# One reduction for both maps' maxima in a pair of attention maps

## The chip, the cores and the metric

The kernel runs on one core of a Trainium2 chip. The metric is the device time of one execution in microseconds (us), the median of several runs. Of the core's engines five matter here: TensorE (PE in the profile, PEld its weight loads), VectorE (DVE), ScalarE (ACT), GpSimd (POOL) and SyncE (SP), which issues most transfers. Each engine works through its own list of instructions in order, and they meet at semaphores.

## The reference, cut to what is computed

The reference is a small network: a first block (a state-space branch beside a windowed attention with sinks, then a mixture of experts) and a second block of two layers, whose token mixer has two full attentions, one of them a difference of two softmaxes. Everything is f32. The change touches the softmax of all three attentions:

```python
def windowed_attention(q, k, v, k_ctx, v_ctx, sinks):
    ...
    s_loc = jnp.where(valid[None, :, None, None], s_loc, -jnp.inf)
    s_ctx = jnp.einsum('bnqhgd,bkhd->bnhgqk', qb, k_ctx, preferred_element_type=f32) * scale
    ...
    p = softmax_with_sink(jnp.concatenate([s_loc, s_ctx], axis=-1), sink)

def _diff_attention(dq, dk, dv, lam):
    s = jnp.einsum('bqhjd,bkhjd->bhjqk', dq, dk).astype(jnp.float32) * ATTN_SCALE
    p = jax.nn.softmax(s, axis=-1)
    a = (p[:, :, 0] - lam * p[:, :, 1]).astype(dv.dtype)
    return jnp.einsum('bhqk,bkhe->bqhe', a, dv)

def _gqa_attention(gq, gk, gv):
    s = jnp.einsum('bqhgd,bkhd->bhgqk', gq, gk).astype(jnp.float32) * ATTN_SCALE
    p = jax.nn.softmax(s, axis=-1).astype(gv.dtype)
    return jnp.einsum('bhgqk,bkhd->bqhgd', p, gv)
```

## The kernel before

All attentions go through one function, `attention_phase`. It is called three times: `window` (first block), `attention0` and `attention1` (the two layers). Its work is a list of pairs. A pair is a tile of 128 queries with two score maps, i = 0 and 1: the two maps that are subtracted (a differenced pair, `diff`), or two query heads (an undifferenced pair). The number of keys of a pair is 512 or 640 in the window, with a column more for the sink. In the layers it is 256 for the context's queries (layer 0 only, 16 pairs) and 768 for the latent ones (32 pairs a layer: for each of four query tiles four differenced pairs and then four undifferenced ones).

Both score maps of pair p lie side by side in three banks of PSUM, the other three banks hold those of pair p+1 or p-1, and the last two (`flat_t`) take whatever is being turned. A pair passes through these steps, each by its line in the kernel before:

- `score` (TensorE, L1306): both maps' scores.
- `mask` (VectorE, window only, L1408 and L1413): sink column and mask.
- `peak` (VectorE, L1423): the negated maximum of a map along the keys, to `shift`. Two instructions a pair, and both wait for both maps' scores.
- `exponential` (ScalarE, L1369): the exponential of a map with its sum. Both wait until both maxima are there.
- `inverse` (VectorE, L1432), and in a differenced pair the ratio (L1435) and the mixture of the two maps (L1438).
- `transpose` (TensorE, L1324, called the turning below): 128x128 pieces of a map into `flat_t`; once in a differenced pair, twice in an undifferenced one. Behind the last comes the inverse, spread over a tile (POOL L1397, TensorE L1328).
- `copy_turned`: the turned map from PSUM to `prob_t`. ScalarE copies it (L1377). Where an undifferenced pair has more than 512 keys (`split`), ScalarE copies the first 512 columns and VectorE the rest (L1447).
- `values` (TensorE, L1344) and `scale` (VectorE, L1452): the product with the values, and its scaling.

The order is written out by hand, as a software pipeline in which iteration p works on four pairs at once. TensorE's list in iteration p is: the turning of map 0 of pair p-2 (if undifferenced), scores of p, the other turning of p-2, values of p-3. VectorE's list is in the last loop of the function below, and ScalarE's and GpSimd's are in theirs. A turning waits until the copies of the one before it have emptied `flat_t`: `pt_act` counts those of ScalarE, `pt_dve` those of VectorE. Scores of pair p wait for the exponentials of pair p-2, which used the same banks.

Of the kernel before, what the change touches and what calls it, by code (L numbers as in the profile page):

```python
# [18 lines left out]
ALU = mybir.AluOpType  # L19
ACT = mybir.ActivationFunctionType  # L20
AX = mybir.AxisListType
# [1184 lines left out]
def attention_phase(core, name, pairs, masked=None, neg_lambda=None):  # L1206
# [12 lines left out]
    nc, ps = core.nc, core.ps  # L1219
    sink = 0 if masked is None else 1  # L1220
    N = len(pairs)
# [6 lines left out]
    with core.phase(name) as ph:  # L1228
        prob = ph.sb("prob", [P, 4, T + 8])
        prob_t = ph.sb("prob_t", [P, 4, T + P])  # L1230
        shift = ph.sb("shift", [P, 4])
# [12 lines left out]
        def both_maps(p):  # L1244
            flat = ps[:, 3 * (p % 2):3 * (p % 2) + 3, :].rearrange("p b n -> p (b n)")
            return flat.rearrange("p (i n) -> p i n", i=2)

        def scores(p, i):
            flat = ps[:, 3 * (p % 2):3 * (p % 2) + 3, :].rearrange("p b n -> p (b n)")
            return flat[:, i * T:(i + 1) * T]  # L1250
# [3 lines left out]
        def acc(p):  # L1254

            return ps[:, 3 * (p % 2) + 2, 0:P]

        def factor(p):
            b, keys = 2 * (p % 2) + sides[p] - 1, pairs[p]["keys"]
            return prob_t[:, b, keys:keys + P]  # L1260

        def turned(p, i):

            return pairs[p]["keys"] + (P if i == sides[p] - 1 else 0)

        def turn(p, i):

            return turns[p] - sides[p] + i + 1
# [5 lines left out]
        def columns(p):  # L1274
            return pairs[p]["keys"] + sink
# [11 lines left out]
        @block.sync  # L1287
        def _(sp):
            core.stream.load(sp)
# [71 lines left out]
        @block.scalar  # L1361
        def _(act):
            def exponential(p, i):
                n, b = columns(p), 2 * (p % 2) + i
                act.wait_ge(peak_ready, 2 * p + 2)
                if p >= 2:
                    act.wait_ge(t_done, turns[p - 2])
                    act.wait_ge(inv_ready, p - 1)
                nc.scalar.activation(prob[:, b, 0:n], scores(p, i)[:, 0:n], ACT.Exp, bias=shift[:, b:b + 1],  # L1369
                                     accum_out=sums[:, b:b + 1]).then_inc(p_ready, 1)  # L1370

            def copy_turned(p, i):
                n = 512 if split[p] else turned(p, i)
                act.wait_ge(t_done, turn(p, i))
                if p >= 2:
                    act.wait_ge(o_done, turns[p - 2])
                nc.scalar.activation(prob_t[:, 2 * (p % 2) + i, 0:n], flat_t[:, 0:n], ACT.Copy) \  # L1377
                    .then_inc(pt_act, 1)

            for p in range(1, N + 2):  # L1380
                if p - 1 < N:
                    exponential(p - 1, 0)
                if 0 <= p - 2 and sides[p - 2] == 2:
                    copy_turned(p - 2, 0)
                if p - 1 < N:
                    exponential(p - 1, 1)
                if 0 <= p - 2:
                    copy_turned(p - 2, sides[p - 2] - 1)
# [13 lines left out]
        @block.vector  # L1402
        def _(dve):
            def mask(p):
                pr, keys = pairs[p], pairs[p]["keys"]
                for done in s_done:
                    dve.wait_ge(done, p + 1)
                nc.vector.tensor_copy(both_maps(p)[:, :, keys:keys + 1],  # L1408
                                      core.row[:, pr["sink"]:pr["sink"] + 2].unsqueeze(2)).then_inc(sink_set, 1)
                at, tile, n = pr["masked"]  # L1410
                part = both_maps(p).rearrange("p i (t k) -> p i t k", k=P)[:, :, at:at + 2 * n - 1:2, :]
                hidden = masked[:, pr["tile"], :].rearrange("p (t k) -> p t k", k=P)[:, tile:tile + 2 * n - 1:2, :]
                nc.vector.tensor_tensor(part, part, hidden.unsqueeze(1).broadcast_to([P, 2, n, P]), ALU.add) \  # L1413
                    .then_inc(keys_masked, 1)

            def peak(p, i):
                b = 2 * (p % 2) + i
                if sink:
                    dve.wait_ge(sink_set, p + 1)
                    dve.wait_ge(keys_masked, p + 1)  # L1420
                for done in s_done:
                    dve.wait_ge(done, p + 1)
                nc.vector.tensor_reduce(shift[:, b:b + 1], scores(p, i)[:, 0:columns(p)], AX.X, ALU.max,  # L1423
                                        negate=True).then_inc(peak_ready, 1)

            def inverse(p):

                keys, b, r = pairs[p]["keys"], 2 * (p % 2), p % 2
                dve.wait_ge(p_ready, 2 * p + 2)
                if p >= 2:  # L1430
                    dve.wait_ge(spread_ready, p - 1)
                nc.vector.reciprocal(inv[:, b:b + 2], sums[:, b:b + 2]).then_inc(inv_ready, 1)  # L1432
                if pairs[p]["diff"]:
                    dve.wait_ge(inv_ready, p + 1)
                    nc.vector.tensor_scalar(ratio[:, r:r + 1], inv[:, b + 1:b + 2], sums[:, b:b + 1], neg_lambda,  # L1435
                                            ALU.mult, ALU.mult).then_inc(ratio_ready, 1)
                    dve.wait_ge(ratio_ready, mixes[p])
                    nc.vector.scalar_tensor_tensor(prob[:, b, 0:keys], prob[:, b + 1, 0:keys], ratio[:, r:r + 1],  # L1438
                                                   prob[:, b, 0:keys], ALU.mult, ALU.add).then_inc(mixed, 1)

            def copy_turned(p, i):
                if split[p]:
                    dve.wait_ge(t_done, turn(p, i))
                    if p >= 2:
                        dve.wait_ge(o_done, turns[p - 2])
                    n = turned(p, i)
                    nc.vector.tensor_copy(prob_t[:, 2 * (p % 2) + i, 512:n], flat_t[:, 512:n]) \  # L1447
                        .then_inc(pt_dve, 1)

            def scale(p):  # L1450
                dve.wait_ge(o_done, turns[p])
                nc.vector.tensor_tensor(pairs[p]["out"], acc(p), factor(p), ALU.mult).then_inc(o_out, 1)  # L1452

            for p in range(N + 3):
                if 0 <= p - 2 < N and sides[p - 2] == 2:
                    copy_turned(p - 2, 0)
                if p < N:
                    if sink:
                        mask(p)
                    peak(p, 0)  # L1460
                if 0 <= p - 2 < N and sides[p - 2] == 2:
                    copy_turned(p - 2, 1)
                if p < N:
                    peak(p, 1)
                if p >= 3:
                    scale(p - 3)
                if 0 <= p - 1 < N:
                    inverse(p - 1)
# [2851 lines left out]
```

## Time and profile before

| | |
|---|---|
| median of 3 runs | 3977.87 us (3971.72 to 3980.1) |
| the profiled execution's own time | 3978.67 us |
| its span, first to last instruction | 3976.8 us |
| TensorE busy | 3739.0 us (94%) |
| VectorE busy | 1873.2 us (47%) |
| ScalarE busy | 828.5 us (21%) |
| all instructions of line 1423 on VectorE | 130.5 us in the two layers and 23.3 us in the window |

The times of all rows come from one profiled execution, of 3978.67 us. Engine shares are averages over the whole program; the attention stages take some 60 us of it (window) and some 180 and 150 us (layers 0 and 1).

### The profile page before, as it was taken

Reading aid. Unit: us, or ns where it says so; the run is one execution under the profiler, and the core shown is the slowest. Engines: PE = TensorE matmul, PEld = TensorE weight load, DVE = VectorE, ACT = ScalarE, POOL = GpSimd, SP = SyncE. Lnnn points to the kernel's source line nnn. Section 1 sums busy time; section 2 is a strip of 40 time slices with the busy share of each in tenths; the row PEclk is TensorE's granted clock in tenths of the full one; section 3 lists DMA queues with packets and bytes.
Section 4 is the critical chain, followed back from the end, with each engine's and each line's share of the span. In section 5 each row is a group of like instructions: output and inputs, shape, how many; then the busy total and the mean of one; then the engine's idle time right before and its main releaser. Section 6 shows DMA issues by size and latency. Waiting matters only on the chain. (4 is left out here: it accounts for less than half of the span.)

```text
span 3976.8 us, 47932 instructions
## 1 busy us (share of the span) xinstructions
PE 3739.0 (94%) x18304; PEld 2560.6 (64%) x18304; DVE 1873.2 (47%) x3526; ACT 828.5 (21%) x1685; POOL 1010.2 (25%) x876
## 2 busy tenths in 40 slices
PE   8987779999899999999999999999999999999998
PEld 6875545555475577555555555555887777778887
DVE  4366332222412276787544557655225655143445
ACT  3124111111201265111213000001214611230001
POOL 1301200000023211223332222232152034443443
PEclk9988889999999999999999999999999999999999
DMA  5410399999511100222220322321111012212221
GB/s 220 191 49 17 154 355 394 396 392 393 236 48 53 48 2 11 80 85 79 93 93 32 117 106 106 112 100 53 48 64 33 12 64 77 92 64 96 85 85 53
DMA packets 72446, 476.18 MB, mean 120 GB/s; under 512 B 8288, under 2 KB 9696, under 8 KB 18976
## 3 DMA queue, kind: packets, MB, share of 16 engines
q1 hardware_dynamic: 69008, 462.40, 31.1%
q0 software_dynamic: 2640, 8.65, 0.8%
q8 instruction: 148, 2.42, 0.3%
q10 hardware_dynamic: 576, 2.10, 0.1%
q14 instruction: 74, 0.61, 0.0%
HBM read 468.92 MB, written 4.19 MB: 119 GB/s over the span
## 5 line engine op out<-in xcount | busy, mean ns | idle before, releaser
L1027 PE MATMUL ps<-projected,weight_ring 128*128 128x384 f32 (+1 forms) x672 | 245.8, 521 | 0.0
L3541 PE MATMUL ps<-projected,weight_ring 128*128 128x384 f32 (+1 forms) x768 | 223.0, 434 | 1.2 <-DVE mlp_u L3740 0.7
L2438 DVE SCALAR_TENSOR_TENSOR sb_x_all<-ps,sb_modulation_ada,sb_x_all 128x512 f32<-128x512 f32 x144 | 106.5, 750 | 245.3 <-PE ps L2274 215.8
L1027 PEld LDWEIGHTS ps<-projected,weight_ring 128*128 128x128 f32 x672 | 127.7, 190 | 106.1 <-issue 45.9
L3541 PEld LDWEIGHTS ps<-projected,weight_ring 128*128 128x128 f32 x768 | 144.8, 190 | 62.5 <-issue 3.0
L3541 PE MATMUL ps<-projected,mlp_weight_sums 128*128 128x384 f32 x480 | 165.8, 488 | 0.0
L2961 DVE SCALAR_TENSOR_TENSOR projected<-projected,sb_vectors 128x497 f32<-128x497 f32 (+26 forms) x270 | 157.8, 649 | 1.6
L3541 PE MATMUL ps<-h2b,weight_ring 128*128 128x384 f32 (+1 forms) x512 | 152.4, 442 | 6.5 <-ACT h2b L940 6.5
L2821 PE MATMUL ps<-projected,gate_sums 128*128 128x384 f32 (+1 forms) x512 | 150.7, 438 | 5.0 <-POOL gate_sums L3101 5.0
L2110 POOL DMA_INDIRECT h<-tokens,own_tokens x31 | 31.1, 1003 | 488.1 <-PE ps L2245 429.3
L1423 DVE TENSOR_REDUCE attention_shift<-ps 128x1 f32<-128x768 f32 (+1 forms) x160 | 130.5, 844 | 47.6 <-PE ps L1306 47.4
L2821 PE MATMUL ps<-h2b,weight_ring 128*128 128x384 f32 (+1 forms) x512 | 150.4, 437 | 2.0 <-PEq L258 2.0
L420 DVE SCALAR_TENSOR_TENSOR mlp_mod_products<-weight_ring,sb_silu_c,mlp_mod_products 128x256 f32<-128x256 f32 x280 | 150.5, 607 | 0.0
L2821 PE MATMUL ps<-h2b,gate_sums 128*128 128x384 f32 (+1 forms) x512 | 149.7, 435 | 0.6 <-POOL gate_sums L3098 0.4
L3525 POOL TENSOR_TENSOR mlp_weight_sums<-weight_ring 128x512 f32<-128x512 f32 x30 | 42.4, 1412 | 414.2 <-DMA weight_ring<-w_stream 345.0
L3416 DVE TENSOR_TENSOR projected<-ps,projected 128x384 f32<-128x384 f32 (+1 forms) x72 | 35.3, 490 | 237.7 <-PE ps L3321 237.7
L2799 POOL TENSOR_TENSOR merged<-merged,gates_sigmoid 128x768 f32<-128x768 f32 (+1 forms) x44 | 67.1, 1536 | 282.3 <-DVE gates_sigmoid L3027 282.3
L1369 ACT ACTIVATE attention_prob<-ps,attention_shift 128x768 f32<-128x768 f32 (+1 forms) x160 | 129.3, 813 | 34.7 <-DVE attention_shift L1423 34.5
L2261 PE MATMUL ps<-expert_weights,experts_x_turned 128*64 128x256 f32 x944 | 129.1, 381 | 1.9 <-DVE experts_x_turned L2430 1.9
L2337 PE MATMUL ps<-expert_weights,experts_hidden_turned 128*64 128x512 f32 x528 | 123.5, 609 | 7.6 <-DMA expert_weights<-w_moe 4.7
L3541 PEld LDWEIGHTS ps<-projected,mlp_weight_sums 128*128 128x128 f32 x480 | 90.6, 191 | 60.8 <-issue 0.8
L3541 PEld LDWEIGHTS ps<-h2b,weight_ring 128*128 128x128 f32 x512 | 97.6, 193 | 48.6 <-issue 11.3
(666 smaller groups left out, 7686.5 us busy)
## 6 DMA issues: line engine op xcount, KB each, us to landing
weight_ring<-w_stream SPq DMA_DIRECT2D x217, 1024.0 KB, 5.0
expert_weights<-w_moe SPq DMA_DIRECT2D x125, 1024.0 KB, 23.3
weight_ring<-w_moe SPq DMA_DIRECT2D x40, 1024.0 KB, 23.7
h2b<-w_moe SPq DMA_DIRECT2D x33, 1024.0 KB, 22.5
weight_ring<-w_stream SPq DMA_DIRECT2D x16, 512.0 KB, 3.7
weight_ring<-w_stream SPq DMA_DIRECT2D x16, 384.0 KB, 3.3
sb_x_all<-xT SPq DMA_DIRECT2D x4, 768.0 KB, 6.8
tokens<-h_tokens ACTq DMA_DIRECT2D x4, 512.0 KB, 9.4
```

What stands on the lines that cost most here:

```text
L420: ins = self.core.nc.vector.scalar_tensor_tensor(acc, w[:, k, :], c, acc, ALU.mult, ALU.add)
L1027: ins = nc.tensor.matmul(core.ps[:, 2 * slot + half, 0:n], w_of(k), h_of(k)[:, a:a + n], start=(first and k == 0), stop=(last and k == chu ...
L1369: nc.scalar.activation(prob[:, b, 0:n], scores(p, i)[:, 0:n], ACT.Exp, bias=shift[:, b:b + 1], accum_out=sums[:, b:b + 1]).then_inc(p_read ...
L1423: nc.vector.tensor_reduce(shift[:, b:b + 1], scores(p, i)[:, 0:columns(p)], AX.X, ALU.max, negate=True).then_inc(peak_ready, 1)
L2261: ins = nc.tensor.matmul(out[OWN * j:OWN * (j + 1), :], x_t[:, k, :], w[j][:, k, :], start=(k == 0), stop=(k == KD - 1), skip_group_check= ...
L2337: ins = nc.tensor.matmul(down[OWN * r:OWN * (r + 1), :], hid_t[:, k % 2, OWN * (k // 2):OWN * (k // 2 + 1)], w[j][:, k, :], start=(k == 0) ...
L2438: v.scalar_tensor_tensor(core.x[:, k, NCTX:T], ps[:, bank, :], core.mods["ada"][:, 40 + k, 1:2], core.x[:, k, NCTX:T], ALU.mult, ALU.add). ...
L2799: nc.gpsimd.tensor_tensor(mm, mm, sig[:, r, :], ALU.add).then_inc(added, 1)
L2821: ins = nc.tensor.matmul(acc, wq[:, k, :], bq[:, k, :], start=(first and k == 0), stop=(last and k == 3), skip_group_check=True)
L2961: ins = nc.vector.scalar_tensor_tensor(pr[:, acc + c, lo:hi], pr[:, val + c, lo + d:hi + d], w, pr[:, acc + c, lo:hi], ALU.mult, ALU.add)
L3525: pool_op.tensor_tensor(s[:, 0], q.a21(w), q.a22(w), ALU.add).then_inc(s_ready, 1)
L3541: ins = nc.tensor.matmul(acc, wq[:, k, :], bq[:, k, :], start=(first and k == 0), stop=(last and k == 3), skip_group_check=True)
```

## The change

The two reductions of a pair become one, over both maps, with two results for each of the 128 queries. It counts `peak_ready` up by one a pair instead of two, and the exponentials wait accordingly. In VectorE's order the copy of the second turned map of pair p-2, which stood between the two reductions, now stands behind the one.

```diff
             def exponential(p, i):
                 n, b = columns(p), 2 * (p % 2) + i
-                act.wait_ge(peak_ready, 2 * p + 2)
+                act.wait_ge(peak_ready, p + 1)
...
-            def peak(p, i):
-                b = 2 * (p % 2) + i
+            def peaks(p):
+                b = 2 * (p % 2)
                 if sink:
                     dve.wait_ge(sink_set, p + 1)
                     dve.wait_ge(keys_masked, p + 1)
                 for done in s_done:
                     dve.wait_ge(done, p + 1)
-                nc.vector.tensor_reduce(shift[:, b:b + 1], scores(p, i)[:, 0:columns(p)], AX.X, ALU.max,
+                nc.vector.tensor_reduce(shift[:, b:b + 2], both_maps(p)[:, :, 0:columns(p)], AX.X, ALU.max,
                                         negate=True).then_inc(peak_ready, 1)
...
                 if p < N:
                     if sink:
                         mask(p)
-                    peak(p, 0)
+                    peaks(p)
                 if 0 <= p - 2 < N and sides[p - 2] == 2:
                     copy_turned(p - 2, 1)
-                if p < N:
-                    peak(p, 1)
                 if p >= 3:
                     scale(p - 3)
```

VectorE's list in a layer, at the last undifferenced pairs of a group with 768 keys; before:

```order
L1447 COPY attention_prob_t<-ps 128x256
L1423 TENSOR_REDUCE attention_shift<-ps 128x1
L1447 COPY attention_prob_t<-ps 128x384
L1423 TENSOR_REDUCE attention_shift<-ps 128x1
L1452 TENSOR_TENSOR projected<-ps,attention_prob_t 128x128
L1432 RECIPROCAL attention_inverse<-attention_sums 128x2
```

The same place after (a reduction is listed by what it writes):

```order
L1447 COPY attention_prob_t<-ps 128x256
L1423 TENSOR_REDUCE attention_shift<-ps 128x2
L1447 COPY attention_prob_t<-ps 128x384
L1452 TENSOR_TENSOR projected<-ps,attention_prob_t 128x128
L1432 RECIPROCAL attention_inverse<-attention_sums 128x2
```

The copy of 384 columns (256 of the second turned map, and the 128 of the spread inverse) has one reduction of both maps ahead of it where it had that of one map, and none behind it.

VectorE's list in the window, at a pair with 512 keys behind one with 640 two iterations earlier; before:

```order
L1447 COPY window_prob_t<-ps 128x128
L1408 COPY ps<-sb_rows 128x2
L1413 TENSOR_TENSOR ps<-ps,window_mask 128x2x128
L1423 TENSOR_REDUCE window_shift<-ps 128x1
L1447 COPY window_prob_t<-ps 128x256
L1423 TENSOR_REDUCE window_shift<-ps 128x1
L1452 TENSOR_TENSOR mixed<-ps,window_prob_t 128x128
```

The same place after:

```order
L1447 COPY window_prob_t<-ps 128x128
L1408 COPY ps<-sb_rows 128x2
L1413 TENSOR_TENSOR ps<-ps,window_mask 128x2x128
L1423 TENSOR_REDUCE window_shift<-ps 128x2
L1447 COPY window_prob_t<-ps 128x256
L1452 TENSOR_TENSOR mixed<-ps,window_prob_t 128x128
```

Here too the copy of the second turned map moves behind the maxima of both maps. In differenced pairs, in pairs with 256 keys, and where the earlier pair has 512, nothing stood between the two reductions. The lists of TensorE, ScalarE and GpSimd keep their order.

## Rows read from the trace of the kernel before

**Rows 1.** Busy time by engine in the window stage and in layer 0's 768-key pairs.

```profile
core 0: us, PE busy (x) PEld busy (x) DVE busy (x) ACT busy (x) POOL busy (x), PEclk, DMA share, GB/s
336.00:400.00 64.00, 57.84 (x570) 44.70 (x568) 41.85 (x110) 42.63 (x96) 6.38 (x16) 0.98 0.01 2
1430.00:1557.00 127.00, 121.28 (x1146) 101.30 (x1146) 90.65 (x172) 81.14 (x157) 11.56 (x29) 1.00 0.01 1
```

**Rows 2.** Line 1423, durations in ns: minimum, median, maximum, and forms.

```profile
L1423 DVE TENSOR_REDUCE attention_shift<-ps x160: 411/948/959, 1379.5 to 3162.4; 128x1 f32<-128x768 f32 x128, 128x1 f32<-128x256 f32 x32
L1423 DVE TENSOR_REDUCE window_shift<-ps x32: 679/753/825, 336.8 to 393.6; 128x1 f32<-128x513 f32 x16, 128x1 f32<-128x641 f32 x16
```

**Rows 3.** Waits in layer 0, 1415 to 1554 us: total, times, longest.

```profile
ACT attention_prob L1369 <- DVE attention_shift L1423: 14.6, 16, 1.0
...
PEld ps L1324 <- issue: 6.5, 23, 0.3
...
PEld ps L1324 <- ACT attention_prob L1369: 1.5, 2, 1.1
```

**Rows 4.** Timeline of undifferenced pairs: start us, duration us, engine, line, [idle before].

```profile
1483.01 0.96 DVE L1423 TENSOR_REDUCE attention_shift<-ps 128x1 f32<-128x768 f32 x1 [1.18 <-PE ps L1306]
...
1483.88 0.55 DVE L1447 COPY attention_prob_t<-ps 128x384 f32<-128x384 f32 x1
...
1485.17 0.64 PEld L1324 LDWEIGHTS ps<-sb_constants,attention_prob 128*128 128x128 f32 x6 [0.17 <-issue]
...
1485.33 0.90 ACT L1369 ACTIVATE attention_prob<-ps,attention_shift 128x768 f32<-128x768 f32 x1 [0.91 <-DVE attention_shift L1423]
...
1487.68 0.96 DVE L1423 TENSOR_REDUCE attention_shift<-ps 128x1 f32<-128x768 f32 x1 [1.18 <-PE ps L1306]
```

**Rows 5.** Timeline of differenced pairs of the same layer.

```profile
1465.03 1.82 DVE L1423 TENSOR_REDUCE attention_shift<-ps 128x1 f32<-128x768 f32 x2
1465.17 0.64 PEld L1324 LDWEIGHTS ps<-sb_constants,attention_prob 128*128 128x128 f32 x6 [0.71 <-DVE attention_prob L1438]
...
1465.99 1.50 PE L1344 MATMUL ps<-attention_prob_t,dv 128*128 128x128 f32 x12
...
1467.53 0.29 DVE L1452 TENSOR_TENSOR projected<-ps,attention_prob_t 128x128 f32<-128x128 f32 x1 [0.68 <-PE ps L1344]
...
1468.24 1.02 DVE L1438 SCALAR_TENSOR_TENSOR attention_prob<-attention_prob,attention_ratio 128x768 f32<-128x768 f32 x1
...
1469.31 0.64 PEld L1324 LDWEIGHTS ps<-sb_constants,attention_prob 128*128 128x128 f32 x6 [0.71 <-DVE attention_prob L1438]
```

**Rows 6.** Timeline: VectorE on 512 elements of PSUM, in pieces and whole.

```profile
384.49 0.69 DVE L1413 TENSOR_TENSOR ps<-ps,window_mask 128x512 f32<-128x512 f32 x1
...
1565.35 0.69 DVE L2707 COPY spectral_grouped<-ps 128x512 f32<-128x512 f32 x1 [1.94 <-PE ps L2628]
```

**Rows 7.** Timeline: the first exponential of layer 1.

```profile
3030.25 0.90 ACT L1369 ACTIVATE attention_prob<-ps,attention_shift 128x768 f32<-128x768 f32 x1 [4.52 <-DVE attention_shift L1423]
```

**Rows 8.** Waits in the window stage, 336 to 400 us.

```profile
PEld ps L1324 <- ACT window_prob L1369: 6.6, 7, 1.5
```

**Rows 9.** Timeline at the first undifferenced pair of a group.

```profile
1473.93 0.96 DVE L1423 TENSOR_REDUCE attention_shift<-ps 128x1 f32<-128x768 f32 x1 [1.18 <-PE ps L1306]
...
1474.54 1.50 PE L1344 MATMUL ps<-attention_prob_t,dv 128*128 128x128 f32 x12
...
1475.77 0.69 PEld L1324 LDWEIGHTS ps<-sb_constants,attention_prob 128*128 128x128 f32 x6
```

**Rows 10.** Timeline of the window at two copies between maxima.

```profile
377.23 0.69 DVE L1423 TENSOR_REDUCE window_shift<-ps 128x1 f32<-128x513 f32 x1
...
377.84 0.41 DVE L1447 COPY window_prob_t<-ps 128x256 f32<-128x256 f32 x1
...
378.53 0.53 PEld L1324 LDWEIGHTS ps<-sb_constants,window_prob 128*128 128x128 f32 x5 [0.17 <-issue]
...
381.09 0.69 DVE L1423 TENSOR_REDUCE window_shift<-ps 128x1 f32<-128x513 f32 x1
...
382.34 0.42 PEld L1324 LDWEIGHTS ps<-sb_constants,window_prob 128*128 128x128 f32 x4 [0.17 <-issue]
```

## The prediction

> **What bounds the kernel now.** I first took the stretches by engine [rows 1]. In the window stage TensorE is busy for 57.84 of 64.00 us, in layer 0's pairs over all keys for 121.28 of 127.00 us. VectorE has 90.65 us in the same 127, so it is no throughput bound: what a VectorE edit is worth depends on which waits of TensorE hang on it. Next I looked at the maxima themselves, line 1423 [rows 2]: 128 instructions of 768 columns, 32 of 256, 16 of 513 and 16 of 641, two a pair: 96 pairs in the two layers and 16 in the window.
>
> Then who waits, in layer 0 [rows 3]. ScalarE's exponentials wait for the maxima 16 times, 14.6 us in all, and this is the wait that the edit appears to aim at. TensorE, however, waits at the turning (line 1324) for ScalarE's exponentials only twice, 1.5 us; 23 of its gaps there are "issue", 6.5 us, released by nothing visible. So TensorE paces the undifferenced pairs, and the exponentials have room. In the timeline of such pairs [rows 4] the maxima of two successive pairs begin at 1483.01 and 1487.68, a period of 4.67 us, and the gap of TensorE ahead of its turning at 1485.17 is 0.17 us of issue.
>
> Differenced pairs go round another loop [rows 5]. The values end at 1465.99 + 1.50 = 1467.49, the scaling starts at 1467.53, the mixture at 1468.24, and the next turning at 1469.31, 0.05 us after the mixture's end at 1469.26. The maxima (1465.03 to 1466.85) lie beside this, and VectorE then idles 0.68 us. They are not on the loop.
>
> **The change, part by part.** *The fused maximum.* Two reduces of 768 behind each other take 1.82 us [rows 5]. A reduce of 256 takes 0.411 us and one of 768 takes 0.948 [rows 2]: 0.537 us for 512 elements, or 1.049 ns each. Twice 768 in one instruction is then 0.96 + 768 x 1.049 ns = 1.76 us, a saving of some 0.06 us; for 513 and 641 columns it is as much, and about 0.07 on average. The trace has no reduce that makes two results. The floor is this per-element rate, and the ceiling is 1.82, nothing saved. I take 1.76, because cutting an access into pieces costs nothing in the nearest rows [rows 6]: the mask addition takes 512 elements of PSUM in four pieces in 0.69 us, and a plain copy of 512 in one piece also takes 0.69.
>
> The saving is worth something only where TensorE waits for exponentials: at the opening of each of three stages, where the first exponential waits for the maxima [rows 7], and at window pairs without a VectorE copy between the maxima, where the turning waits for ScalarE 7 times [rows 8]. I count 12 pairs of openings and 6 window pairs: 18 x 0.07 = **-1.3 us**. At the other pairs it only lengthens idle time.
>
> The Trainium skill, "VectorE: DVE Perf Modes", section "The DRAIN you can't avoid", says that a next VectorE instruction doesn't start until the one before has left the pipe. The trace differs: the copy starts 0.87 us after a reduce of 0.96 [rows 4]. By that rule the copy below would start 0.09 us later at each of 26 places, and the sum would be 2.3 us higher.
>
> *The moved copy.* The two maxima of an undifferenced pair p had the copy of pair p-2's second turned map between them; now it stands behind both. Nobody but TensorE waits for that copy: the next turning, of map 0 of pair p-1, writes the two PSUM banks that it empties, and behind that turning, in TensorE's queue, stand the next scores, the second turning and the values. The next maxima wait for those scores, so a delay here is not recovered.
>
> Steady state [rows 4]: maxima start at 1483.01, the copy at 1483.88 and it ends at 1484.43; TensorE gets to the turning at 1485.17, so that it now has 0.74 us to spare, 2.16 after the maxima. After the change the copy starts 1.76 - 0.09 = 1.67 after the maxima (0.09 is the overlap of successive instructions, 0.96 less 0.87). It takes 0.55, and TensorE resumes 0.05 later (the gap from the mixture to the turning [rows 5]): 1.67 + 0.55 + 0.05 = 2.27. That is **0.11 us late**.
>
> First undifferenced pair of a group [rows 9]: the values ahead of that turning belong to a differenced pair, and TensorE comes to it at 1475.77, 1.84 after the maxima at 1473.93. The copy's 2.27 makes this **0.43 us late**.
>
> Counts: each layer has four groups (four query tiles) of four differenced and four undifferenced pairs with 768 keys. A group has one late place of the second kind and two of the first. The copy of the fourth pair delays nothing, because the next turning waits for the mixture in any case. In the last group of a layer there are no maxima ahead of the later copies, and the turning behind it is followed by waits for ScalarE: I leave both its small ones out. That is 8 x 0.43 = 3.4 and 12 x 0.11 = 1.3 us.
>
> Window: eight of sixteen pairs have 640 keys and so a VectorE copy; six of them have maxima ahead of it and turnings behind it that matter. A fused 513 takes 0.69 + 513 x 1.049 ns = 1.23; less the overlap of 0.08, with the copy's 0.41 and 0.05 it is 1.61. TensorE came after 1.30 (377.23 to 378.53) and 1.25 (381.09 to 382.34) [rows 10]: 0.31 and 0.36 late, three of each, **2.0 us**.
>
> *ScalarE's wait* is for the same event as before (both maxima), so no wait is added. In undifferenced pairs the exponentials start about 0.5 us earlier, into room that TensorE doesn't use; in the steady rows the first one starts at 1485.33, behind the second maximum. The copies are not made longer, and no DMA or queue is touched.
>
> **Sum**: 3.4 + 1.3 + 2.0 - 1.3 = +5.4 us. Against the profiled execution's own 3978.67 us this is 3984.1; the median of the runs shown, 3977.87, lies 0.8 lower, so 3983.3 on its scale. 0.2%, about what a measurement of this kernel can tell from no change, is 8.0 us.
>
> **Rivals.** *The exponentials are the true pace* (faster). If the issue gaps of TensorE hide waits for ScalarE, every pair gains its 0.07 us (112 x 0.07 = 7.8, to 3970), and the 28 pairs with a copy between their maxima gain its half microsecond as well (another 13, to 3957). For it: 14.6 us of ScalarE's waits for maxima in layer 0. Against: TensorE named ScalarE at only two turnings there. It decides if more than about 0.11 us per steady pair is gained ahead of TensorE. Chance 0.09.
>
> The Trainium skill, same page, section on the TRN2 errata, puts VectorE at 120 cycles plus one per element from PSUM, so a merged instruction saves 0.125 us; this speaks for that rival. It would make 14 us of 112 pairs, but the rows of two reduces in 1.82 us show that the pair costs less than two single times already.
>
> *The late copy is absorbed*: the margin of 0.11 us is thin, and the 0.17 us issue gap ahead of the turning could cover it; the 0.43 would have to vanish too, if TensorE came late there anyway. Then only the savings stay: -1.3, 3977. For it: 0.11 is less than 0.17. Against: before the change the gap was there with all semaphores long up. With the steady places alone absorbed it is +4.1, still my forecast. Chance 0.17.
>
> *Larger*: the fused instruction saves nothing (0.06 more at 26 places, 1.6, and the 1.3 of savings gone), and TensorE's 0.17 gap comes behind the wait rather than in it (0.12 x 26 = 3.1). Either gives +8 to +9, both +11.4: 3986 to 3989. For it: no row shows TensorE waiting for this copy. Chance 0.20, nearly all slower by over 0.2%.
>
> **Numbers.** My forecast (+3 to +8 us, 3981 to 3986) has 0.54. The range reaches from the absorbed case to the larger one, 3977 to 3990, and leaves out the faster rival and a tail above. Slower by over 0.2% is the larger rival and the edge of mine, 0.24; faster is the first rival, 0.09; the rest, 0.67, is within 0.2%.
>
> **What would show it.** Half the instructions on line 1423, of 1.76 us for 768 keys; undifferenced pairs with a period near 4.78 instead of 4.67 and TensorE's turning released by VectorE's copy 2.27 us after the maxima; differenced pairs unchanged at the 4.14 from turning to turning (1465.17 to 1469.31 [rows 5]). I am wrong if steady undifferenced pairs get shorter (the first rival), if the turning still comes 2.16 and 1.84 after the maxima (the second), or if the fused instruction takes 1.82 or more.

## The result and the profile after

The changed kernel takes 3985.52 us (median of 20 runs, 3977.22 to 3990.84), the kernel before, beside it, 3977.82 us (20 runs, 3968.53 to 3985.18). The ratio is 1.0017, with a 95% interval of 1.0011 to 1.0023: slower by 7.7 us, a loss that many runs resolve. The forecast was 3983.3 us. The loss lies within the 0.2% (8.0 us) of the forecast's middle class, but only just.

The page of after: span, instructions, and VectorE's and TensorE's busy time, share and count.

```profile
span 3986.5 us, 47724 instructions
...
PE 3741.1 (94%) x18304; PEld 2563.7 (64%) x18304; DVE 1868.4 (47%) x3430; ACT 831.6 (21%) x1685; POOL 1011.4 (25%) x876
```

VectorE has 4.8 us less work than before (1873.2), and the program is still longer. The instructions of line 1423, against [rows 2]:

```profile
L1423 DVE TENSOR_REDUCE attention_shift<-ps x80: 683/1750/1758, 1386.2 to 3169.0; 128x2 f32<-128x1536 f32 x64, 128x2 f32<-128x512 f32 x16
L1423 DVE TENSOR_REDUCE window_shift<-ps x16: 1225/1360/1493, 342.8 to 401.2; 128x2 f32<-128x1026 f32 x8, 128x2 f32<-128x1282 f32 x8
```

There are 96 instructions where 192 were, and 1.75 us for two maps of 768 keys.

The timeline of undifferenced pairs of layer 0, against [rows 4] and [rows 9]: the first three lines are the first such pair of a group, the next three the steady state.

```profile
1481.16 1.76 DVE L1423 TENSOR_REDUCE attention_shift<-ps 128x2 f32<-128x1536 f32 x1 [1.18 <-PE ps L1306]
...
1482.84 0.55 DVE L1447 COPY attention_prob_t<-ps 128x384 f32<-128x384 f32 x1
...
1483.50 0.64 PEld L1324 LDWEIGHTS ps<-sb_constants,attention_prob 128*128 128x128 f32 x6 [0.42 <-issue]
1483.53 0.84 PE L1324 MATMUL ps<-sb_constants,attention_prob 128*128 128x128 f32 x6 [0.26 <-DVE attention_prob_t L1447]
...
1486.02 1.76 DVE L1423 TENSOR_REDUCE attention_shift<-ps 128x2 f32<-128x1536 f32 x1 [1.17 <-PE ps L1306]
...
1487.69 0.55 DVE L1447 COPY attention_prob_t<-ps 128x384 f32<-128x384 f32 x1
...
1488.35 0.64 PEld L1324 LDWEIGHTS ps<-sb_constants,attention_prob 128*128 128x128 f32 x6 [0.35 <-issue]
...
1490.87 1.76 DVE L1423 TENSOR_REDUCE attention_shift<-ps 128x2 f32<-128x1536 f32 x1 [1.18 <-PE ps L1306]
```

The copy starts 1.68 us after the maxima, ends at 1483.39 and at 1488.24, and each time the turning follows 0.11 us behind it. The turning is 2.34 and 2.33 us behind the maxima, where it was 1.84 in the first pair of a group and 2.16 in the steady state. From maxima to maxima the steady period is now 4.85 us; it was 4.67. The period behind the first maxima is 4.86 us (1481.16 to 1486.02); it was 4.40, from 1473.93 [rows 9] to this line of before:

```profile
1478.33 0.96 DVE L1423 TENSOR_REDUCE attention_shift<-ps 128x1 f32<-128x768 f32 x1 [1.18 <-PE ps L1306]
```

So of the 0.50 us that the first turning is late, about 0.05 is made up before the next maxima. The trace itself names VectorE's copy as the releaser, at the matmuls of 1483.53; the weight loads in front of them call the same wait "issue".

The differenced pairs between two turnings, against [rows 5]:

```profile
1472.40 0.64 PEld L1324 LDWEIGHTS ps<-sb_constants,attention_prob 128*128 128x128 f32 x6 [0.71 <-DVE attention_prob L1438]
...
1475.48 1.02 DVE L1438 SCALAR_TENSOR_TENSOR attention_prob<-attention_prob,attention_ratio 128x768 f32<-128x768 f32 x1
1476.55 0.64 PEld L1324 LDWEIGHTS ps<-sb_constants,attention_prob 128*128 128x128 f32 x6 [0.71 <-DVE attention_prob L1438]
```

The period is 4.15 us where it was 4.14, and TensorE still resumes 0.05 us behind the mixture. The window, against [rows 10]:

```profile
372.78 1.23 DVE L1423 TENSOR_REDUCE window_shift<-ps 128x2 f32<-128x1026 f32 x1
...
373.93 0.41 DVE L1447 COPY window_prob_t<-ps 128x256 f32<-128x256 f32 x1
...
374.45 0.42 PEld L1324 LDWEIGHTS ps<-sb_constants,window_prob 128*128 128x128 f32 x4 [0.59 <-issue]
```

The turning is 1.67 us behind the maxima, where 1.25 and 1.30 were read before. The waits in layer 0, against [rows 3], over the same pairs, which stand 6.6 us later in this trace (1421.6 to 1560.6 us):

```profile
PEld ps L1324 <- issue: 9.4, 27, 0.4
...
ACT attention_prob L1369 <- DVE attention_shift L1423: 7.0, 16, 0.9
...
PEld ps L1324 <- ACT attention_prob L1369: 0.4, 1, 0.4
```

ScalarE's wait for the maxima fell from 14.6 to 7.0 us, the wait that one would have aimed at. TensorE's issue gaps rose from 6.5 to 9.4.

To place the loss, I took the starts of the scalings (line 1452, one a pair), which mark the pairs off. Before and then after, by stage (count, durations in ns, first and last start):

```profile
L1452 DVE TENSOR_TENSOR mixed<-ps,window_prob_t x16: 279/280/292, 348.0 to 402.0; 128x128 f32<-128x128 f32 x16
L1452 DVE TENSOR_TENSOR projected<-ps,attention_prob_t x48: 278/291/293, 1386.3 to 1560.1; 128x128 f32<-128x128 f32 x48
L1452 DVE TENSOR_TENSOR projected<-ps,attention_prob_t x32: 278/291/293, 3040.9 to 3172.7; 128x128 f32<-128x128 f32 x32
```

```profile
L1452 DVE TENSOR_TENSOR mixed<-ps,window_prob_t x16: 277/279/292, 353.9 to 410.7; 128x128 f32<-128x128 f32 x16
L1452 DVE TENSOR_TENSOR projected<-ps,attention_prob_t x48: 279/291/293, 1392.9 to 1569.4; 128x128 f32<-128x128 f32 x48
L1452 DVE TENSOR_TENSOR projected<-ps,attention_prob_t x32: 290/292/292, 3046.1 to 3180.7; 128x128 f32<-128x128 f32 x32
```

From first to last scaling the stages took 54.0, 173.8 and 131.8 us, and now take 56.8, 176.5 and 134.6. To the hundredth, in the timeline, that is +2.82, +2.74 and +2.79, in all +8.35 us (called the **stage sum** below). Pair by pair, a group of a layer loses 0.50, 0.18 and 0.18 us at three successive pairs, and the step before them is 0.05 shorter. That 0.05 is no time won: there the mark itself, the scaling, comes earlier behind the shorter reduction, and the 0.50 after it gives it back (by the maxima, the group's first period grows by some 0.45). A layer's last group loses 0.50 and 0.05. No other pair of the layers moves, apart from two context pairs that gain 0.07 each and the first of layer 1, which gains 0.09.

### The profile page after: what moved, and what is told of

Its sections match the earlier page's. It is cut to its first block and busy times, and to the rows that moved or that the text cites. A ratio compares the mean times of both kernels' runs of the same rounds, so it can differ in the third digit from the quotient of the medians.

```text
span 3986.5 us, 47724 instructions
## 1 busy us (share of the span) xinstructions
PE 3741.1 (94%) x18304; PEld 2563.7 (64%) x18304; DVE 1868.4 (47%) x3430; ACT 831.6 (21%) x1685; POOL 1011.4 (25%) x876
## 5 line engine op out<-in xcount | busy, mean ns | idle before, releaser
L1423 DVE TENSOR_REDUCE attention_shift<-ps 128x2 f32<-128x1536 f32 (+1 forms) x80 | 123.2, 1540 | 46.8 <-PE ps L1306 46.7
L2819 PEld LDWEIGHTS ps<-h2b,weight_ring 128*128 128x128 f32 x512 | 97.1, 193 | 49.6 <-issue 14.1
```

Of the source, the lines that this page charges most:

```text
L1423: nc.vector.tensor_reduce(shift[:, b:b + 2], both_maps(p)[:, :, 0:columns(p)], AX.X, ALU.max, negate=True).then_inc(peak_ready, 1)
L2819: ins = nc.tensor.matmul(acc, wq[:, k, :], bq[:, k, :], start=(first and k == 0), stop=(last and k == 3), skip_group_check=True)
```

## The experiments

Each stage sum below is the change against the trace of before, worked out like the +8.35. Theories: **the late copy** (mine), **the exponentials** (they set the pace, and the merging helps), **the instruction** (merging as such costs or saves).

**The order alone.** Two reductions, as before, but both ahead of the copy.

```diff
                 if p < N:
                     if sink:
                         mask(p)
                     peak(p, 0)
+                    peak(p, 1)
                 if 0 <= p - 2 < N and sides[p - 2] == 2:
                     copy_turned(p - 2, 1)
-                if p < N:
-                    peak(p, 1)
```

> Two reductions as before, but both ahead of the copy of the second turned map: the move without the merging. Theory (TensorE waits for the late copy): the copy starts 1.82 - 0.09 = 1.73 us after the maxima begin instead of 1.67, ends 0.55 later, and TensorE turns 0.11 after that: 2.40 us behind the maxima where the changed kernel shows 2.34. First undifferenced pairs are late by 0.56 us (8 places), steady ones by 0.24 (12), the window by about 3.3 in all: some +10 to +11 us over the kernel before, 3988. Rival (the merged reduction is what costs, through its two rows or three banks): no merged reduction, so 3978.

Measured: 3989.55 us beside 3977.65 (ratio 1.0032, 1.002 to 1.0044), stage sum +10.28.

```profile
1479.74 1.82 DVE L1423 TENSOR_REDUCE attention_shift<-ps 128x1 f32<-128x768 f32 x2 [1.18 <-PE ps L1306]
1481.48 0.55 DVE L1447 COPY attention_prob_t<-ps 128x384 f32<-128x384 f32 x1
...
1482.14 0.64 PEld L1324 LDWEIGHTS ps<-sb_constants,attention_prob 128*128 128x128 f32 x6 [0.48 <-issue]
```

The turning is 2.40 us behind the maxima, 0.06 more than after, as the 1.82 of two reductions against 1.76 ask. The order alone makes the loss, and the merged instruction gives some of it back: 10.28 - 8.35 = 1.9 us.

**One instruction where nothing stands between.** The kernel before, with one reduction in the pairs that have no copy between their maxima.

```diff
+    apart = [p >= 2 and split[p - 2] for p in range(N)]
+    maxima = np.cumsum([2 if x else 1 for x in apart]).tolist()
...
-                act.wait_ge(peak_ready, 2 * p + 2)
+                act.wait_ge(peak_ready, maxima[p])
...
-                nc.vector.tensor_reduce(shift[:, b:b + 1], scores(p, i)[:, 0:columns(p)], AX.X, ALU.max,
+                m, part = (1, scores(p, i)[:, 0:columns(p)]) if apart[p] else (2, both_maps(p)[:, :, 0:columns(p)])
+                nc.vector.tensor_reduce(shift[:, b:b + m], part, AX.X, ALU.max,
...
-                if p < N:
+                if p < N and apart[p]:
                     peak(p, 1)
```

> One reduction a pair wherever nothing stood between the two; where a VectorE copy stood between them (28 pairs) both the two reductions and the copy stay in the old order. 84 of 112 pairs are merged. Theory: no copy is late, and only the small savings are left (0.07 us at some pairs at the openings, in the window and at the entry of undifferenced groups): 0 to -1 us, 3977.3, the same as before within what can be told. Rival (the merged reduction costs): most of the 7.7 us of the changed kernel, 3984.

Measured: 3978.5 us, ratio 1.0001 (0.9992 to 1.001). The trace counts 61 merged pairs of 96. The window changed by -0.20 us and layer 1 by -0.07. Layer 0 changed by +0.82: two pairs of the context lose 0.94 together, and two others gain 0.07 each. The stretches of the two that lose are these (of this kernel, then of before; busy us of each engine, and PEclk, the granted clock, ahead of the last two columns):

```profile
1404.00:1410.00 6.00, 4.62 (x28) 2.96 (x26) 3.95 (x12) 3.16 (x12) 1.20 (x3) 0.78 0.00 0
```

```profile
1400.00:1406.00 6.00, 3.97 (x32) 2.31 (x29) 4.76 (x17) 3.46 (x14) 1.20 (x3) 1.00 0.00 1
```

TensorE's granted clock is 0.78 there on average: 1.00 (2.4 GHz) from 1404 to 1407 us and 0.50 (1.2 GHz) from 1408 to 1410. Ahead of the fall TensorE waits twice for 1.09 us for a mixture. In the kernel before it has the same two waits of 1.09 us at these pairs and keeps 2.4 GHz, so what the merging has to do with the fall, if anything, is not shown. In the medians merging costs nothing and is worth nothing; in the stages it gives 0.06 to 0.09 us at a few pairs. The instruction theory falls.

**The copy ahead of the merged maxima.** The other place that the copy can have.

```diff
                 if p < N:
                     if sink:
                         mask(p)
-                    peaks(p)
                 if 0 <= p - 2 < N and sides[p - 2] == 2:
                     copy_turned(p - 2, 1)
+                if p < N:
+                    peaks(p)
```

> One reduction a pair, but the copy of the second turned map stands ahead of it, so the copy is never late and the maxima are: in steady undifferenced pairs they begin about 1.31 us after the scores are there and end about 0.8 us later than in the kernel before. Theory (exponentials have some 0.6 to 0.7 us of room ahead of TensorE): the room is used up and TensorE waits 0.1 to 0.25 us a pair for ScalarE instead: +2 to +7 us, 3980 to 3985. Rival (the exponentials pace the pairs): 0.8 us at 28 pairs, +22, 4000. If the room is larger than read: 3978.

Measured: 3990.42 us, ratio 1.0032 (1.002 to 1.0044), stage sum +11.21. This is a miss: I expected +2 to +7 us.

```profile
1443.98 0.56 DVE L1447 COPY attention_prob_t<-ps 128x384 f32<-128x384 f32 x1 [1.99 <-PE ps L1328]
1444.45 1.75 DVE L1423 TENSOR_REDUCE attention_shift<-ps 128x2 f32<-128x1536 f32 x1
...
1446.24 0.90 ACT L1369 ACTIVATE attention_prob<-ps,attention_shift 128x768 f32<-128x768 f32 x1 [1.66 <-DVE attention_shift L1423]
...
1447.79 0.64 PEld L1324 LDWEIGHTS ps<-sb_constants,attention_prob 128*128 128x128 f32 x6 [0.60 <-ACT attention_prob L1369]
...
1460.93 0.73 PEld L1306 LDWEIGHTS ps<-projected 64*128 64x128 f32 x6 [0.39 <-DVE projected L1452]
```

Now VectorE waits 1.99 us for the turning ahead of the copy, with the maxima queued behind; the exponentials come late, and TensorE waits for them. The period is 4.82 us. What I had left out is in the last row: the scaling stands behind the maxima in VectorE's list, and where a group ends, the next group's scores wait for that scaling. A group loses 0.75, 0.32, 0.15 and 0.15 us, 1.37 in all, where the changed kernel loses 0.50, 0.18 and 0.18. So the exponentials do set the pace if they are made late enough: in the first pair of this group they start 4.78 us behind the start of the scores (1441.46 to 1446.24), where it was 4.03 before (1472.22 to 1476.25). Where the copy stood before, TensorE hardly waited for them [rows 3].

**No late copy.** The changed kernel, but ScalarE makes the whole copy of the second map, and VectorE only shares that of the first, ahead of the maxima.

```diff
-    wide = np.cumsum([n * w for n, w in zip(sides, split)]).tolist()
+    wide = np.cumsum(split).tolist()
...
-            return wide[p] - (sides[p] - i - 1) * split[p]
+            return wide[p] + i * split[p]
...
-                n = 512 if split[p] else turned(p, i)
+                n = 512 if split[p] and i == 0 else turned(p, i)
...
-                if split[p]:
+                if split[p] and i == 0:
```

> The changed kernel, with the whole second turned map copied by ScalarE (896 columns instead of 512; in the window 768), so that VectorE has no copy behind the one reduction; VectorE still copies its part of the first turned map. Theory (the late copy is the whole cost): ScalarE's copy of 0.92 us ends about 0.4 us ahead of the turning in steady layers' pairs, so the layers' +5.5 us vanish; in the window ScalarE is nearly full and may give back 0 to 2: 3977 to 3980. Rival (the cost lies in the merged reduction or in the exponentials' new time): 3984 to 3986 as in the changed kernel.

Measured: 3974.76 us, ratio 0.9994 (0.9986 to 1.0003), stage sum -0.69.

```profile
1481.16 1.76 DVE L1423 TENSOR_REDUCE attention_shift<-ps 128x2 f32<-128x1536 f32 x1 [1.18 <-PE ps L1306]
...
1483.32 0.64 PEld L1324 LDWEIGHTS ps<-sb_constants,attention_prob 128*128 128x128 f32 x6 [0.17 <-issue]
...
1485.83 1.76 DVE L1423 TENSOR_REDUCE attention_shift<-ps 128x2 f32<-128x1536 f32 x1 [1.18 <-PE ps L1306]
```

The merged maxima are there, and the turning is again 2.16 us behind them, the issue gap 0.17 and the period 4.67, as before. With the late copy gone the whole cost of the change is gone. Whether this version is faster than the kernel before is not settled: its interval holds 1.

**The copy made twice.** The changed kernel with one more copy of the same columns, into a spare buffer, ahead of the second map's.

```diff
+                    if i == 1:
+                        nc.vector.tensor_copy(spare[:, 0:n - 512], flat_t[:, 512:n])
                     nc.vector.tensor_copy(prob_t[:, 2 * (p % 2) + i, 512:n], flat_t[:, 512:n]) \
```

> The changed kernel, with VectorE's copy of the second turned map made twice: first to a spare tile that nobody reads, then to its place. Theory (TensorE's turning waits for the copy): each late place is later by one copy, 0.46 us at 22 places in the layers and 0.33 us at 7 in the window, and the scaling behind the copy, which the mixture of the next differenced pair waits for, is later by some 0.35 us at 6 exits from a group: +13 to +15 us over the changed kernel, 3998 to 4001. Rival (what costs is the merged reduction, or the exponentials): the copy is off the path, so 3985 to 3987.

Measured: 4001.15 us, ratio 1.0051 (1.0036 to 1.0067) to the kernel before, 3979.95 on this chip. The stage sum is +22.41, which is 14.1 over the changed kernel.

```profile
1483.82 1.76 DVE L1424 TENSOR_REDUCE attention_shift<-ps 128x2 f32<-128x1536 f32 x1 [1.18 <-PE ps L1307]
...
1485.50 0.55 DVE L1449 COPY attention_spare<-ps 128x384 f32<-128x384 f32 x1
...
1485.96 0.55 DVE L1450 COPY attention_prob_t<-ps 128x384 f32<-128x384 f32 x1
...
1486.63 0.64 PEld L1325 LDWEIGHTS ps<-sb_constants,attention_prob 128*128 128x128 f32 x6 [0.88 <-ACT attention_prob L1370]
```

The second copy starts 0.46 us behind the first, and the turning moves from 2.34 to 2.81 us behind the maxima, 0.47 later: VectorE's time at this place goes into the end one for one. (The trace ascribes the wait to ScalarE here; the turning follows the copy's end, 1486.51, by 0.12 us, as after.)

**The same kernel again.** The kernel before, profiled on another chip, to see what two traces of one program differ by.

> The kernel before once more, for a second profile of it. All theories expect the same stretches from the first to the last scaling (line 1452) in each attention stage as in its first profile: 54.0 us in the window, 173.8 in layer 0, 131.8 in layer 1, to a few hundredths, except where TensorE's granted clock falls at another moment in a stage's opening. The stretches outside the attention stages may differ by microseconds, and then such differences in the changed kernel's profile are no effect of the change.

Measured: 3976.43 us, one run. The stages changed by 0.00, +0.19 and +0.01 us.

```profile
L1452 DVE TENSOR_TENSOR mixed<-ps,window_prob_t x16: 279/281/292, 352.7 to 406.7; 128x128 f32<-128x128 f32 x16
```

The window is as long as before, but it starts 4.7 us later, in a profile whose span is 2.3 us shorter. Between stages two traces of one program differ by microseconds; within these stages, by 0.2. The 0.19 stands at the first step of layer 0, where TensorE's granted clock was still 0.50 (1389.5 to 1391 us; in the trace of before it was 1.00 behind the first scaling, 1386.5 to 1388). In the trace with the copy ahead, 0.30 of the +11.21 stand at the same step, there too behind a first scaling at the lower clock. That is why the stage sums are compared, and why the 9.7 us between the spans of before and after are not.

**The inverse ahead of the scaling.** This aims at the other loop, that of the differenced pairs: VectorE idles there until the values are done [rows 5], with the mixture behind the scaling. In the kernel before, and in a copy of the version without a late copy, I put the inverse, ratio and mixture first. ScalarE's copy then waits for the scaling too (`o_out`).

```diff
-                    act.wait_ge(o_done, turns[p - 2])
+                    act.wait_ge(o_out, p - 1)
...
-                if p >= 3:
-                    scale(p - 3)
                 if 0 <= p - 1 < N:
                     inverse(p - 1)
+                if p >= 3:
+                    scale(p - 3)
```

> The kernel before, with the inverse, the ratio and the mixture of pair p-1 ahead of the scaling of pair p-3 in VectorE's list (ScalarE's copies of a turned map wait for the scaling of two pairs earlier, which they had behind it before). Theory (a differenced pair's period of 4.14 us is the loop values, scaling, inverse, mixture, turning, in which the scaling is only an order on VectorE, and the maxima lie beside it): the loop opens, the mixture starts some 0.7 us earlier, and a differenced pair falls to about 3.4 to 3.6 us, bounded by TensorE or VectorE: 32 pairs x 0.6 = -15 to -22 us, 3956 to 3963. Rival (the maxima, or ScalarE, pace differenced pairs too): nothing, 3978.

> One reduction a pair, the second turned map copied by ScalarE alone, and the inverse, ratio and mixture ahead of the scaling. Theory: once the differenced pairs are bounded by VectorE or TensorE and no longer by their loop, the merged reduction's 0.06 us a pair and the copy that is gone count a little: as the kernel before with the inverse first, or up to 3 us below it: 3954 to 3962. Rival (ScalarE with the longer copy becomes the pace): above that kernel by 2 to 5 us.

Both missed. The kernel before with this edit takes 3996.51 us (ratio 1.0039, 1.0028 to 1.0051; stage sum +16.63), the other 3989.28 (1.003, 1.0018 to 1.0041; +10.55). The timeline of differenced pairs in the first:

```profile
1462.60 0.73 PEld L1306 LDWEIGHTS ps<-projected 64*128 64x128 f32 x6 [0.59 <-DVE projected L1452]
...
1463.84 1.82 DVE L1423 TENSOR_REDUCE attention_shift<-ps 128x1 f32<-128x768 f32 x2 [1.29 <-PE ps L1306]
...
1466.08 1.02 DVE L1438 SCALAR_TENSOR_TENSOR attention_prob<-attention_prob,attention_ratio 128x768 f32<-128x768 f32 x1
...
1467.01 0.28 DVE L1452 TENSOR_TENSOR projected<-ps,attention_prob_t 128x128 f32<-128x128 f32 x1
...
1467.35 0.73 PEld L1306 LDWEIGHTS ps<-projected 64*128 64x128 f32 x6 [0.71 <-DVE projected L1452]
```

The scaling empties the bank of a product, and the second half of the next scores, which lies in it, waits for that. So a new loop closes: scores to maxima 1.24, maxima to mixture 2.24, mixture to scaling 0.93, scaling to scores 0.34, together 4.75 us a pair where 4.14 was. ScalarE's changed wait was not tried apart from the move. The first twelve steps from scaling to scaling in layer 0, at pairs of 256 keys, got shorter, though: by 2.7 us together in the first kernel and 3.6 in the second. That the short maxima are the reason is not shown, and a version with the edit in those 16 pairs alone was not made.

## Why the prediction was right, point by point

- *What bounds the pairs.* Right. With ScalarE's waits more than halved no undifferenced pair got shorter, and taking the late copy away restored 4.67 us. The differenced pairs kept theirs.
- *The merged maximum*: forecast 1.76 us, measured 1.75. A reduction with two results costs by its elements, no more.
- *The savings*: forecast -1.3 us. In the stages I find two places of 0.06 to 0.07 us in the window, two in layer 0 and one of 0.09 in layer 1, about -0.35 in all. The 18 places that I counted are mostly none.
- *The first pair of a group*: forecast 0.43 at eight places, measured 0.50 at the turning. *The steady pair*: forecast 0.11 at twelve places, measured 0.18. Both turnings came 0.07 later than I had said, in two parts: TensorE resumes 0.11 us behind this copy, where I had taken the 0.05 that it needs behind the mixture (the last section has the cause), and the copy starts 0.01 later. In the first pair 0.05 of this is made up again, which I had not foreseen: 0.45 is left, near my 0.43 partly by luck. By terms that is 8 x 0.45 + 12 x 0.18 = 5.8 instead of 4.7 us; the places that I had left out add 0.05 in each layer.
- *The window*: forecast 2.0 us at six places, measured 2.46 (0.34 to 0.53 each). Another 0.50 near the stage's end was not in my count.
- The measured terms make 5.8 + 0.1 + 2.5 + 0.5 - 0.35 = 8.5, against a stage sum of 8.35 and 7.7 us between the medians. So the mechanism and the late places were right, and the loss was mis-sized by 2.3 to 3 us, in three parts of about 1 us each: the steady pairs, the window and the savings. The rival that I called *larger* named two of these causes, savings that are not there and a gap behind the wait; each is true in part. That the loss still counts as within 0.2% is close to luck: the limit is 8.0 us, and the stage sum lies beyond it.
- *A count was wrong.* I wrote of 96 pairs in the layers and 112 in all. There are 80 and 96, as the instructions of line 1423 say, and 35 of them have a copy between their maxima, not 28. Only prices of the faster rival used these counts (the first part should be 96 x 0.07 = 6.7 us, and the second counts the layers alone).
- *The absorbed rival* fell: the issue gap of 0.17 us became 0.35 and 0.42. It grew by what the copy is late, and didn't cover it.
- *The faster rival* fell with the pairs' period, and with the merging at 61 pairs that left the median where it was.
- The Trainium skill, "VectorE: DVE Perf Modes", section "The DRAIN you can't avoid", has the next operation start only when the pipe is empty, but adds that one that is not held starts earlier. My prediction gave the first half alone and said that the trace differs. The trace agrees with the second half: the copy starts at 1482.84, 0.08 us before the reduction's end at 1482.92.

## What to carry to other kernels

A merged instruction takes the place of two in its queue, and whatever stood between them must go ahead or behind. Price that move first: here the instruction saves 0.06 us and the move costs up to 0.50. Take a margin from the timeline, as the time between a wait's release and the moment at which the waiting engine reaches it, and do it for every engine that the moved work releases, the scaling included. An "issue" gap that grows after an edit can be a wait that the trace doesn't name. Ask also whether the waiting instruction carries the wait itself or has an instruction ahead of it that does: here the second adds 0.06 us at every late place.

## What was not expected of the hardware

TensorE resumes 0.11 to 0.12 us behind VectorE's copy (1483.39 to 1483.50, and 1486.51 to 1486.63 with two copies), but 0.05 behind the mixture (1476.50 to 1476.55) and 0.06 behind the scaling (1467.29 to 1467.35 in the kernel with the inverse first). The trace shows where the difference arises. The kernel's line 1321 is the turning's wait for VectorE's copies, and in the changed kernel, from 1480 to 1490 us, it has an instruction of its own (PEldq is TensorE's sequencer, ahead of the weight loads; the timeline leaves such instructions out):

```profile
L1321 PEldq EVENT_SEMAPHORE  x5: 51/51/51, 1480.2 to 1489.9; - x5
```

It waits for the semaphores of both copies, VectorE's and ScalarE's, while the weight load behind it carries the wait for the exponentials. At all 29 late places of the changed kernel it starts 0.04 us behind the copy's end and takes 0.05, and the weight load starts 0.03 behind it. The mixture's and the scaling's waits stand on the weight load itself, with nothing between. The semaphore is raised 0.01 us behind the end of the copy, the mixture and the scaling alike, so the delay lies on TensorE's side. No run moved the wait onto the weight load, so whether that gives the 0.06 us back is not shown.
